# Who issues the stores of the expert matrices: the loading queue or ScalarE's queue

**Trace summary.** How to read it: one execution, slowest core, us unless ns; L and a number is a source line. 1 busy time by engine, 2 the same in 40 slices (tenths; PEclk the granted TensorE clock), 3 DMA queues, 4 the chain that set the end, 5 groups by cost and what they waited for, 6 DMA issues and landing times. The chain is left out here.

```text
span 4505.2 us, 49138 instructions
## 1 busy us (share of the span) xinstructions
PE 3661.2 (81%) x17580; PEld 2759.8 (61%) x17580; DVE 2892.1 (64%) x5556; ACT 1518.0 (34%) x2202; POOL 1260.1 (28%) x1072
## 2 busy tenths in 40 slices
PE   1899999979568976896675654599999999999895
PEld 1677777767457765785564443366566666665553
DVE  5666666631531256796787758677777777776565
ACT  3444444434433433213676531122122222221211
POOL 0000000000100000000002237577667767665442
PEclk8999999989679987997897877799999999999998
DMA  3111111129148885102435788899999999999996
GB/s 138 36 52 47 50 50 52 54 96 323 61 151 297 300 332 193 61 23 94 126 113 182 229 257 302 325 399 406 377 397 406 401 388 398 406 396 372 358 362 245
DMA packets 384570, 1042.20 MB, mean 231 GB/s; under 512 B 33392, under 2 KB 102384, under 8 KB 381168
## 3 DMA queue, kind: packets, MB, share of 16 engines
q0 software_dynamic: 152352, 563.15, 33.0%
q1 hardware_dynamic: 179808, 334.33, 22.0%
q10 hardware_dynamic: 52208, 142.10, 8.2%
HBM read 897.37 MB, written 142.08 MB: 231 GB/s over the span
## 5 line engine op out<-in xcount | busy, mean ns | idle before, releaser
L2322 POOL DMA_INDIRECT ex_v_rows<-peer_v_dram,expert_of x512 | 634.0, 1238 | 296.0 <-PE psum L2551 148.3
L2454 DVE TENSOR_TENSOR y<-y,psum 128x512 f32<-128x512 f32 x512 | 349.9, 683 | 382.2 <-PE psum L397 379.7
L395 PE MATMUL psum<-h_hi 128*128 128x512 f32 x1024 | 422.0, 412 | 66.4 <-ACT sc_gelu_t L2071 52.3
L2447 DVE CUSTOM_DVE_ANT_1 ex_u_rows<-ex_u_rows,y 128x1024 f32<-128x1024 f32 x352 | 429.7, 1221 | 57.5 <-DMA ex_u_rows<-u_rows_scratch,expert_at 41.6
L2314 POOL DMA_INDIRECT ex_u_rows<-u_rows_scratch,expert_at x352 | 382.9, 1088 | 271.8 <-DVE dots L2447 178.3
L395 PE MATMUL psum<-h_hi,v_hi 128*128 128x512 f32 x1024 | 430.0, 420 | 1.4 <-issue 0.8
L396 PE MATMUL psum<-h_lo,h_hi 128*128 128x512 f32 x1024 | 407.8, 398 | 0.0
L397 PE MATMUL psum<-h_hi,h_lo 128*128 128x512 f32 x1024 | 406.2, 397 | 0.0
L396 PE MATMUL psum<-h_lo,v_hi 128*128 128x512 f32 x1024 | 405.4, 396 | 0.0
L397 PE MATMUL psum<-h_hi,v_lo 128*128 128x512 f32 x1024 | 404.4, 395 | 0.0
L2551 PE MATMUL psum<-ex_v_rows,ex_spread 128*32 128x512 f32 x2048 | 284.8, 629 | 96.6 <-DMA ex_v_rows<-peer_v_dram,expert_of 95.9
(11 more groups left out here) (380 smaller groups left out, 7853.2 us busy)
## 6 DMA issues: line engine op xcount, KB each, us to landing
y<-peer_v_dram SPq DMA_DIRECT2D x128, 512.0 KB, 8.4
route_scratch<-sc_stage SPq DMA_DIRECT2D x32, 1024.0 KB, 10.3
g<-route_scratch SPq DMA_DIRECT2D x128, 256.0 KB, 6.2
att_raw<-w_in_dram SPq DMA_DIRECT2D x48, 512.0 KB, 3.6
sc_u_raw<-peer_uT_dram SPq DMA_DIRECT2D x48, 512.0 KB, 6.4
front_r_in<-peer_uT_dram SPq DMA_DIRECT2D x40, 512.0 KB, 4.8
u_rows_scratch<-front_r_out ACTq DMA_DIRECT2D x40, 512.0 KB, 5.1
y<-peer_uT_dram ACTq DMA_DIRECT2D x40, 512.0 KB
```

What stands on the lines that cost most here:

```text
L395: pe.matmul(out, w_hi, x_hi, start=start, stop=False)
L2322: pool.indirect_dma_start(v_rows[:, r * LANES + lane], None, every_v, bass.IndirectOffsetOnAxis(ap=expert_of[:, m // 32, t:t + 1], axis=0) ...
L2447: dve.tensor_tensor_reduce(out=halves(u_rows[:, r]), in0=halves(u_rows[:, r]), in1=rows, scale=1.0, scalar=0.0, op0=ALU.mult, op1=ALU.add, ...
L2454: dve.tensor_tensor(to, to, ps[:, n % 4], ALU.add).then_inc(added, 1)
```

**Starting point.**

- median of three executions: 4509.48 us (4506.31 to 4510.59)
- profiled execution, its own time: 4506.8 us
- its span in the profile: 4505.2 us
- mean granted clock of TensorE: 0.909
- busy: TensorE, VectorE, ScalarE, GpSimd: 81%, 64%, 34%, 28%
- the stage `route`: about 2078 to 2860 us of the span
- stores of `stage`, 32 of 1024 KB, issue to landing: 10.3 us (median)
- loads of u chunks in this stage, 48 of 512 KB, issue to landing: 6.4 us (median)
- ScalarE idle before copies of u chunks, 2180 to 2800 us, ended by their load: 130.8 us, 17 times

**Computes.**

```python
def peer(h, w_q, sub_keys, exp_u, exp_v):
    q = (h @ w_q).reshape(B, S, PEER_HEADS, 2, PEER_HALF)
    s = jnp.einsum('bshtd,htnd->bshtn', q, sub_keys)
    s_top, i_top = lax.top_k(s, PEER_TOPK)
    cand = s_top[..., 0, :, None] + s_top[..., 1, None, :]
    cand_idx = i_top[..., 0, :, None] * PEER_KEYS + i_top[..., 1, None, :]
    best, sel = lax.top_k(cand, PEER_TOPK)
    idx = jnp.take_along_axis(cand_idx, sel, axis=-1)
    g = jax.nn.softmax(best, axis=-1)
    ...
        u = exp_u[ib]
        a = jax.nn.gelu(jnp.einsum('td,ted->te', xb, u)) * gb
        return jnp.einsum('te,ted->td', a, exp_v[ib])
```

**Change tried.** SyncE's queue in this stage carries the first rows and the loads of u chunks alone. The eight stores of a block's matrix, and before the last block's stores the load of the second rows, are issued by ScalarE, in its own instruction stream, as soon as it has copied the block.

```diff
@@ -1777,8 +1777,6 @@
                 @block.sync
                 def _(sp):
-                    dst = self.route_scr.rearrange("i j (b t) -> b j i t", t=P)
-
                     def load(j):
                         if j >= C:
                             return
@@ -1786,30 +1784,11 @@
                             sp.wait_ge(u_split, j - 1)
                         sp.dma_start(u_raw[:, j % 2], a["peer_uT"][j]).then_inc(u_loaded[j % 2], 16)
-
-                    def store(b, piece):
-                        k = slice(piece * KEYS // PIECES, (piece + 1) * KEYS // PIECES)
-                        sp.dma_start(dst[b, :, k], stage[:, k]).then_inc(stored, 16)
                     FIRST = 2 + SPLITS
                     sp.dma_start(rows[0], self.h2_scr[0]).then_inc(rows_loaded[0], 16)
                     for j in range(FIRST):
                         load(j)
-                    for b in range(ND + 1):
-                        if b == ND:
-                            sp.wait_ge(matrices, ND * QUADS - 2)
-                        if b:
-                            sp.wait_ge(staged, QUADS * b)
-                        if b == ND:
-                            sp.dma_start(rows[1], self.h2_scr[1]).then_inc(rows_loaded[1], 16)
-                        for i in range(PER_BLOCK):
-                            if 0 < b < ND and i < PIECES // 2:
-                                store(b - 1, 2 * i)
-                                store(b - 1, 2 * i + 1)
-                            elif b == ND and i == 0:
-                                for piece in range(PIECES):
-                                    store(b - 1, piece)
-                            load(b * PER_BLOCK + FIRST + i)
-                    for j in range((ND + 1) * PER_BLOCK + FIRST, C):
+                    for j in range(FIRST, C):
                         load(j)
                     sp.wait_ge(stored, 16 * PIECES * ND)
@@ -2057,6 +2036,8 @@
                 @block.scalar
                 def _(act):
+                    dst = self.route_scr.rearrange("i j (b t) -> b j i t", t=P)
+
                     def split(j):
@@ -2116,6 +2097,14 @@
                                 chunk(j + made)
                                 made += 1
                         assert made == PER_BLOCK
+
+                        if b == ND - 1:
+                            act.wait_ge(matrices, ND * QUADS)
+                            act.dma_start(rows[1], self.h2_scr[1]).then_inc(rows_loaded[1], 16)
+                        act.wait_ge(staged, QUADS * (b + 1))
+                        for piece in range(PIECES):
+                            k = slice(piece * KEYS // PIECES, (piece + 1) * KEYS // PIECES)
+                            act.dma_start(dst[b, :, k], stage[:, k]).then_inc(stored, 16)
                     for j in range(LATE, C):
                         chunk(j)
```

**Predicted.** The prediction took each block boundary to end with the next block's first one-hot product, waiting for ScalarE and VectorE; 6 to 8 us later at three boundaries, 20 us in all, nothing behind the fourth block, gave 4530 us, range 4505 to 4550.

**Effect.** New time over old: 1.0064, so slower.

The kernel became slower: 4540.8 us (median of six, 4528.9 to 4543.3) against 4509.1 us, ratio 1.0064, 95% interval 1.0051 to 1.0077, which is 23 to 35 us. The profiled execution has a span of 4538.6 us, 33.4 us over that of before.

What follows compares the result with a forecast made beforehand.

Steps and rivals of the forecast that it cites:

- waits for u chunks that lay late in a boundary: ScalarE's waits for u loads queued behind stores, beside VectorE's routing: claimed to go, the last of them 10.51 us.
- The hold: ScalarE issuing eight stores before the next block's first chunk: 27 to 31 us, from 3.85 us each on the loading queue.
- The step from one engine's queue to the other's: Six stores took the loading queue 23.11 us, 3.85 us each; this rate was applied to ScalarE's eight issues.
- VectorE's path: At the 2327 us boundary: first low half at 2356.7 instead of 2332.1, end of routing at 2378.6.
- The steps from the low half on: VectorE from first low half to end of routing: 22 us, where it took 26.4 with 4.5 of waits.
- From the end of routing to the first product: Turn, key copy and first one-hots: some 6 us, an estimate; first product at 2384.6 instead of 2378.5.
- The three boundaries: Boundaries between blocks: each first one-hot product 6 to 8 us later, 20 us in all.
- Behind the fourth block: After the last block VectorE stood still for the stores in any case, so nothing was counted there.
- The strongest way to the other side: ScalarE's issues return at about 0.4 us, most late waits vanish at three boundaries: about 4475 us; faster 0.15.

**Why the prediction held.**

The prediction said slower, 4530 us in a range of 4505 to 4550, by a trade: waits for u chunks that lay late in a boundary go, and a hold of ScalarE that lies ahead of everything comes. Measured were 4540.8 us, against 4509.1 us before.

**The main cause.** The change puts 28.7 us of issuing (25.71 us for eight stores of 1 MB, 2.98 us for the small store caught behind them) into ScalarE's own stream, in one piece, before it has made anything for the next block. VectorE, which needs a high half from ScalarE in the middle of its routing, then stood still for 25.23 us, and TensorE for 17.64 us. The waits removed in exchange had been worth less. The three blocks that begin with such a hold took 452.3 us in place of 424.0 us, +28.3 (+32.1 in a second trace of the changed kernel); the whole kernel lost 31.7 us (23 to 35 by its interval). Two parts were taken apart by experiment: loads and stores on separate queues without the hold made the three blocks 23.5 us shorter and the kernel 0.35% faster (4496.8 us); a hold of 27.75 us with the queues as they were made them 61.1 us longer (4568.8 us). The two do not simply add up: 37.6 us would be left, 28.3 were measured. Why was not shown. The kernel with separate queues and no hold is not quite the changed kernel less its hold: ScalarE issued the loads there, and at one boundary it waited 4.55 us for a ring place and 5.04 us for a load, where the changed kernel waited 2.34 us for one chunk.

**The hold.** I took 27 to 31 us for the eight issues, from six that cost SyncE 23.11 us. It was 25.8, 25.7 and 26.1 us at the three boundaries, a little under that range. The step from one engine's queue to the other's was sound: behind the fourth block eight issues took SyncE 28.35 us before the change and ScalarE 28.57 us after it. That the hold does not go by the number of issues was shown with four stores of 2 MB: 28.3 us held in all, against 28.7 us. And with u loads on the other queue beside them the same eight took SyncE 35.9 us, while each store landed after 13.8 us and not 10.2. The Trainium skill ("DMA: Bandwidth & Descriptors", Issuing engines are not separate DMA queues) says that spreading DMAs over engines only saves the time to initiate them, usually small beside the DMA itself. In this case that time was not small: on average 3.2 us of an engine for each store that landed in 10.2 us.

**VectorE's path.** I expected its first low half 30.2 us and the end of its routing 52.1 us behind the copy that opens the boundary; they came 30.6 and 52.3 us behind it. The steps from the low half on were right (22 us forecast, 21.8 measured). That the low half itself came out is in part luck, since two errors cancel: from the end of that copy the hold lasted 24.7 us and not the 27.0 counted (its first issues run beside the copy), and from its end to the low half it took 4.9 us and not 2.1, since the small store behind the eight, which the sum left out, held ScalarE for 2.98 us.

**From the end of routing to the first product.** Said: some 6 us, called an estimate. Measured at this boundary: 8.7 us (2395.30 to 2404.01). This term was mis-sized. VectorE waited 2.97 us for a gathered row that GpSimd may fetch only once the experts are chosen, and that lands some 7 us later. Before the change 8.7 us passed between the end of routing and that dot product in any case, 4.88 us of them a wait for ScalarE, so the fetch cost nothing:

```profile
2363.40 1.23 DVE L2031 TENSOR_TENSOR h_lo<-sc_u_raw,h_hi 128x1024 fp32r<-128x1024 f32 x1 [4.88 <-ACT h_hi L2063]
...
2367.25 1.22 DVE L2017 CUSTOM_DVE_ANT_0 sc_eq<-sc_eq,sc_rows_first 128x1024 f32<-128x1024 f32 x1
```

With the late waits gone it came to light. At the boundary ahead of the second block, where no rows are gathered, the stretch was 4.7 us. The three boundaries cost 8.1, 9.0 and 8.7 us, where 6 to 8 us each were forecast, and the blocks grew by 2.5 us more inside, nearly all in the fourth, for a reason that was not looked for: 28.3 us and not 20. So the mechanism held and the loss was forecast about a third too small.

**Behind the fourth block.** I counted nothing, as VectorE stood still there in any case. Measured: 2.8 us less. The step held.

**The strongest way to the other side**, issues that return after 0.4 us and a time near 4475 us, did not come. Over the 32 issues the shortest took 0.42 us and the median 3.6 us. But the gain behind it is real: with the stores on the engine that computes nothing and the loads on ScalarE's queue the kernel took 4496.8 us, 0.35% less than before (0.2 to 0.5%).

**What the prediction put too simply.** It named the place of the hold, ahead of everything, and priced its length. With the same eight issues two by two between the chunks of the next block ScalarE was held as long in sum and the three blocks lost 8.4 us, with them in one piece but two chunks later 20.4 us, against 28.3 us. So of the loss some 8 us are the place, some 12 us that it is one piece, and some 8 us are left. The split is rough: each figure comes from one trace, two traces of the changed kernel differ by 3.8 us in this stretch, and the pairs also stood later than the one piece did. By the trace the pieces hide in waits that ScalarE has in any case: between the first pair and the next chunk's gelu it still waits 3.4 us for TensorE. That this explains all of the 12 us was not measured.

**What to carry to other kernels.**

In these runs a large store was free only on the engine that computes nothing: look at how long issuing took on the old queue (here 3.9 us for each MB there, and then 3.2 us on ScalarE), and put that time into the stream of the engine that is to issue, at that very place. If a computing engine must issue a large store, put the pieces between its own waits and not ahead of the work that others wait for. And when loads stand behind stores, try to move the loads, whose issues took ScalarE 0.3 to 1.5 us, and to leave the stores where they are.

**What the runs showed of the hardware.**

- Issues of stores in a row hold their engine, and half as many of twice the size hold it as long: 25.71 us for eight of 1 MB, 21.74 us for four of 2 MB plus 6.56 us for the 256 KB store behind them. At one boundary the first of the eight took 0.41 us, the second 2.21, the others 3.2 to 5.2 us each.
- The next small DMA on that queue is held too: the 256 KB store took 2.98 us to issue where 0.33 us is usual, and before the change a 512 KB load behind two stores took SyncE 3.70 us where 0.33 us is usual.
- The same eight stores took SyncE 35.91 us to issue while ScalarE's queue loaded u chunks beside them, and ScalarE 25.71 us with almost no loads beside them. A store landed after 13.8 us (median) in place of 10.2.
- The stretch ahead of the first changed instruction differed by up to 9 us between traces (2084.2 to 2093.5 us), as large as one boundary's share of the effect. Marks inside the trace gave the three blocks of the changed kernel as 452.3 and 456.1 us in two traces.
